# Norms over channels: per-tile chains replaced by a few gathered rows and a second product

### What is the reference?

```
def rms_norm(x, g):
    xf = x.astype(jnp.float32)
    return (xf * lax.rsqrt(jnp.mean(xf * xf, -1, keepdims=True) + LN_EPS)).astype(x.dtype) * g

def l2_normalize(x):
    xf = x.astype(jnp.float32)
    return (xf * lax.rsqrt(jnp.sum(xf * xf, -1, keepdims=True) + LN_EPS)).astype(x.dtype)
...
    q = (rms_norm(cq, q_norm) @ w_uq)...        # cq 256 channels
    kv = (rms_norm(ckv, kv_norm) @ w_ukv)...    # ckv 128 channels
...
    return (rms_norm(o, norm_g) * (1.0 - lam_init))...   # differential, heads of 64
...
    q = l2_normalize(q.reshape(b, t, DN_HEADS, DN_DK)) * (DN_DK ** -0.5)
    k = l2_normalize(k.reshape(b, t, DN_HEADS, DN_DK))
...
    return rms_norm(o.astype(px.dtype), norm_g)...       # delta rule, heads of 64
```

### What was edited?

One function, `normalise`, takes the place of both norm functions. Per chunk of rows it sums the squares of all tiles into 2, 4 or 8 rows of one bank (weights of 128 x 2, 4 or 8), takes one root and one reciprocal on those rows, and spreads them over the 128 channels with a second fp32 product per tile (2, 4 or 8 partitions deep), whose result VectorE reads from PSUM as it scales. The small matrices are loaded at the start of each phase. Four buffers hold squares where two did. In nd, one product of 128 columns per row tile adds the softmax totals where two per tile of channels did. The independent product's share is placed at twice as many or more points, with a smaller number at each. Each chunk is stored in one transfer of both tiles.

```diff
-C_ID, C_ONE, C_PERM, C_BLK, C_TRIF, C_TRIB, C_PAIR, C_STRICT, C_JOIN, C_N = 0, 1, 2, 3, 4, 5, 6, 8, 10, 15
+C_ID, C_ONE, C_PERM, C_SUM, C_TRIF, C_TRIB, C_PAIR, C_STRICT, C_JOIN, C_OVER, C_WIDE, C_N = 0, 1, 2, 3, 4, 5, 6, 8, 10, 15, 19, 21
+SUM_HEADS, SUM_GROUPS = 0, 32
...
-def normalise_columns(nc, m, l, name, out, tiles, ones, factor, mean, gain, chunks=CHUNKS, rate=4):
...
+def normalise(nc, m, l, name, x, js, rows, sum_at, group, over_at, mean, eps, gain, factor, rate, tot=None, first=0, branch=None):
+    chunks = [(at, width) for at, width in CHUNKS if at >= first * P]
+    n_c, n_j = len(chunks), len(js)
+    SQ, OVER = 4, (2, 3, 6)
+    fill = m.dense
+    fill.plan(2 * n_c * n_j, rate)
     with ExitStack() as st:
         sb = lambda n, s, d=F32: st.enter_context(nc.sbuf_tensor(f"{n}_{name}{l}", s, d))
+        sums = sb("sums", [P, 2 * MAPS * 2])
+        over = sb("over", [MAPS, 4, P])
+        sq = sb("sq", [P, SQ, 512])
+        inv = sb("inv", [MAPS, 2, 512])
+        gains = sb("gains", [P, 1])
+        with phase(nc, "const_in", "gain_in", "gained", "tot_sq", "squared", "summed", "rooted", "inverted", "spread", "scaled",
+                   "stored") as (
+                block, const_in, gain_in, gained, tot_sq, squared, summed, rooted, inverted, spread, scaled, stored):
+            groups = max(group(j) for j in js) + 1
             @block.sync
             def _(sp):
+                sp.dma_start(sums[:], m.d_const[:, C_SUM, 0:4 * MAPS] if sum_at == SUM_HEADS else
+                             m.d_const[:, C_SUM, SUM_GROUPS:SUM_GROUPS + 4 * MAPS]).then_inc(const_in, 16)
+                sp.dma_start(over[:, 0:groups], m.d_const[0:MAPS, over_at:over_at + groups]).then_inc(const_in, 16)
+                if branch is None:
+                    fill.load(sp)
+                    return
+                for half in range(2):
+                    sp.dma_start(gains[half * HD:(half + 1) * HD], m.d_bvec[l, gain:gain + HD].rearrange("(p a) -> p a", a=1)
+                                 ).then_inc(gain_in, 16)
+                for c, (at, width) in enumerate(chunks):
+                    fill.load(sp, 2 * n_j * c)
+                    sp.wait_ge(scaled, n_j * (c + 1))
+                    sp.dma_start(m.d_y[:, 2 * branch:2 * branch + 2, at:at + width], x[:, :, at:at + width]).then_inc(stored, 16)
                 fill.load(sp)
+                sp.wait_ge(stored, 16 * n_c)
             @block.gpsimd
             def _(pool):
+                n = 0
+                for c, (at, width) in enumerate(chunks):
+                    for j in js:
+                        if n >= SQ:
+                            pool.wait_ge(summed, n - SQ + 1)
+                        part = x[:, j, at:at + width]
+                        pool.tensor_tensor(sq[:, n % SQ, 0:width], part, part, ALU.mult).then_inc(squared, 1)
+                        n += 1
+                    fill.cut(pool, 2 * n_j * c)
                 fill.cut(pool)
             @block.tensor
             def _(pe):
+                pe.wait_ge(const_in, 32)
+                if tot is not None:
+                    pe.wait_ge(tot_sq, 1)
+                points = 0
+                def add(c):
+                    nonlocal points
+                    at, width = chunks[c]
+                    own = m.ps[0:rows, c % 2, 0:width]
+                    if c >= 2:
+                        pe.wait_ge(rooted, c - 1)
+                    for b in range(width // P if tot is not None else 0):
+                        pe.matmul(own[:, b * P:(b + 1) * P], tot[:, at // P + b, 0:rows], m.ident, start=b == 0, stop=False)
+                    for a, j in enumerate(js):
+                        n = c * n_j + a
+                        pe.wait_ge(squared, n + 1)
+                        pe.matmul(own, sums[:, (MAPS if sum_at == SUM_HEADS else 2) * a:][:, 0:rows], sq[:, n % SQ, 0:width],
+                                  start=a == 0 and tot is None, stop=a == n_j - 1).then_inc(summed, 1)
+                        points += 1
+                        fill.tensor(pe, points)
+                def wide(c):
+                    nonlocal points
+                    at, width = chunks[c]
+                    pe.wait_ge(inverted, c + 1)
+                    for a, j in enumerate(js):
+                        n = c * n_j + a
+                        if n >= len(OVER):
+                            pe.wait_ge(scaled, n - len(OVER) + 1)
+                        pe.matmul(m.ps[:, OVER[n % len(OVER)], 0:width], over[0:rows, group(j)], inv[0:rows, c % 2, 0:width],
+                                  start=True, stop=True).then_inc(spread, 1)
+                        points += 1
+                        fill.tensor(pe, points)
+                for c in range(n_c):
+                    add(c)
+                    if c:
+                        wide(c - 1)
+                wide(n_c - 1)
                 fill.tensor(pe)
             @block.scalar
             def _(act):
+                for c, (at, width) in enumerate(chunks):
+                    act.wait_ge(summed, n_j * (c + 1))
+                    if c >= 2:
+                        act.wait_ge(spread, n_j * (c - 1))
+                    act.activation(inv[0:rows, c % 2, 0:width], m.ps[0:rows, c % 2, 0:width], ACT.Sqrt, scale=1.0 / mean,
+                                   bias=m.eps[0:rows, 0:1] if eps else 0.0).then_inc(rooted, 1)
+                    fill.move(act, 2 * n_j * c)
                 fill.move(act)
             @block.vector
             def _(dve):
+                if tot is not None:
+                    dve.scalar_tensor_tensor(out=tot[:, first:], in0=tot[:, first:], scalar=HD * EPS, in1=tot[:, first:],
+                                             op0=ALU.mult, op1=ALU.mult).then_inc(tot_sq, 1)
+                if branch is not None:
+                    dve.wait_ge(gain_in, 32)
+                    dve.tensor_scalar(gains[:], gains[:], factor, None, ALU.mult).then_inc(gained, 1)
+                    dve.wait_ge(gained, 1)
+                def scale(c):
                     at, width = chunks[c]
+                    for a, j in enumerate(js):
+                        n = c * n_j + a
+                        dve.wait_ge(spread, n + 1)
+                        part = x[:, j, at:at + width]
+                        f = gains[:, 0:1] if branch is not None else gain(j)
+                        dve.scalar_tensor_tensor(out=part, in0=part, scalar=f, in1=m.ps[:, OVER[n % len(OVER)], 0:width],
+                                                 op0=ALU.mult, op1=ALU.mult).then_inc(scaled, 1)
+                for c, (at, width) in enumerate(chunks):
+                    dve.wait_ge(rooted, c + 1)
+                    own = inv[0:rows, c % 2, 0:width]
+                    dve.reciprocal(own, own).then_inc(inverted, 1)
+                    if c:
+                        scale(c - 1)
+                scale(n_c - 1)
...
         project(nc, m, l, T_MLA, 4, raw, CHUNKS, "pa")
-        normalise_columns(nc, m, l, "na", raw, [[0, 1], [2]], m.ones, None, lambda g: P * len(g),
-                          lambda j: m.vec[:, V_QN + j:V_QN + j + 1], rate=6)
+        normalise(nc, m, l, "na", raw, range(3), 2, SUM_GROUPS, lambda j: j // 2, C_WIDE, 1, True,
+                  lambda j: m.vec[:, V_QN + j:V_QN + j + 1], None, 2)
...
-        normalise_turned(nc, m, l, "nd", 2, y_t, tot, tiles[0], B_DFN, 1.0 - lam_init)
-def normalise_turned(nc, m, l, name, branch, y_t, tot, first, gain_at, factor):
...
+        normalise(nc, m, l, "nd", y_t, range(2), HEADS, SUM_HEADS, lambda j: j, C_OVER, HD, False, B_DFN, 1.0 - lam_init, 3,
+                  tot, tiles[0], 2)
 def convolve(nc, m, l, qkv):
...
         project(nc, m, l, T_DN, 6, qkv, CHUNKS, "pn")
         convolve(nc, m, l, qkv)
-        normalise_columns(nc, m, l, "nn", qkv, [[0], [1], [2], [3]], m.blocks, lambda j: HD ** -0.5 if j < 2 else 1.0,
-                          lambda g: 1, None)
+        normalise(nc, m, l, "nn", qkv, range(4), MAPS, SUM_HEADS, lambda j: j, C_OVER, 1, True,
+                  lambda j: HD ** -0.5 if j < 2 else 1.0, None, 2)
         turn_keys(nc, m, l, qkv, kv)
         decay_gates(nc, m, l, g)
         delta_rule(nc, m, l, qkv, kv, o, g)
-        normalise_turned(nc, m, l, "nh", 3, o, None, tiles[0], B_DNN, 1.0)
+        normalise(nc, m, l, "nh", o, range(2), HEADS, SUM_HEADS, lambda j: j, C_OVER, HD, True, B_DNN, 1.0, 3,
+                  None, tiles[0], 3)
...
-        const = sb("const", [P, 3, P])
-        m.ident, m.ones, m.blocks = const[:, 0], const[:, 1], const[:, 2]
+        const = sb("const", [P, 2, P])
+        m.ident, m.ones = const[:, 0], const[:, 1]
...
                 sp.dma_start(const[:, 0:2], d_const[:, C_ID:C_ID + 2]).then_inc(loaded, 16)
-                sp.dma_start(const[:, 2], d_const[:, C_BLK]).then_inc(loaded, 16)
-                sp.wait_ge(loaded, 32)
+                sp.wait_ge(loaded, 16)
...
     const[C_ID] = i == j
     const[C_ONE] = 1
```

(27 more changed lines are left out.)

### What did one profiled run look like?

How to read it: one execution, slowest core, us unless ns; L and a number is a source line. 1 busy time by engine, 2 the same in 40 slices (tenths; PEclk the granted TensorE clock), 3 DMA queues, 4 the chain that set the end, 5 groups by cost and what they waited for, 6 DMA issues and landing times. The chain is left out here.

```text
span 4291.7 us, 62661 instructions
## 1 busy us (share of the span) xinstructions
PE 3493.8 (81%) x25404; PEld 2717.9 (63%) x25404; DVE 1902.8 (44%) x2995; ACT 1119.0 (26%) x1970; POOL 1095.9 (26%) x1154
## 2 busy tenths in 40 slices
PE   5877888678869899998775887986779779889776
PEld 2765556466657777887561765665557567667665
DVE  3224542693455553104453224533962645551245
ACT  2202331581222212114202202321751222111330
POOL 1102101441134432225201102002530244433340
PEclk7978999799989999999897888998999889999898
DMA  4101002201021113336524101004110221214462
GB/s 176 45 32 40 7 27 89 55 23 62 29 66 55 58 39 112 117 117 205 194 93 178 45 32 46 7 24 125 29 40 34 67 66 53 61 46 142 160 231 90
DMA packets 202578, 334.38 MB, mean 78 GB/s; under 512 B 22976, under 2 KB 96448, under 8 KB 200640
## 3 DMA queue, kind: packets, MB, share of 16 engines
q1 hardware_dynamic: 173504, 283.34, 20.6%
q10 hardware_dynamic: 28800, 47.20, 3.0%
HBM read 249.45 MB, written 81.00 MB: 77 GB/s over the span
## 5 line engine op out<-in xcount | busy, mean ns | idle before, releaser
L89 PE MATMUL ps<-hh,wh_ds 128*128 128x512 f32 (+1 forms) x1600 | 667.6, 417 | 80.6 <-ACT out_ds L183 30.3
L90 PE MATMUL ps<-hl,wh_ds 128*128 128x512 f32 (+1 forms) x1600 | 607.0, 379 | 0.0
L91 PE MATMUL ps<-hh,wl_ds 128*128 128x512 f32 (+1 forms) x1600 | 605.4, 378 | 0.0
L89 PEld LDWEIGHTS ps<-hh,wh_ds 128*128 128x128 f32 x1600 | 313.1, 196 | 169.7 <-issue 49.6
L90 PEld LDWEIGHTS ps<-hl,wh_ds 128*128 128x128 f32 x1600 | 314.4, 197 | 59.2 <-issue 16.0
L91 PEld LDWEIGHTS ps<-hh,wl_ds 128*128 128x128 f32 x1600 | 312.9, 196 | 55.7
L196 POOL CAST wh_ds<-raw_ds 128x512 fp32r<-128x512 f32 x160 | 107.8, 674 | 759.8 <-PE ps L91 266.4
L183 ACT ACTIVATE out_ds<-ps 128x512 f32<-128x512 f32 (+1 forms) x200 | 110.4, 552 | 577.9 <-PE ps L91 528.2
L198 POOL TENSOR_TENSOR wl_ds<-raw_ds,wh_ds 128x512 fp32r<-128x512 f32 x160 | 212.5, 1328 | 12.8
L1035 DVE TENSOR_REDUCE nmx_d<-ps 128x1 f32<-128x1280 f32 (+1 forms) x144 | 194.0, 1366 | 41.1 <-PE ps L964 40.9
L2105 DVE TENSOR_TENSOR y_ag<-y_ag,gate_ag 128x512 f32<-128x512 f32 (+1 forms) x40 | 26.4, 659 | 408.0 <-ACT gate_ag L2087 408.0
(11 more groups left out here) (318 smaller groups left out, 7604.6 us busy)
## 6 DMA issues: line engine op xcount, KB each, us to landing
gate_sums<-out_ds ACTq DMA_DIRECT2D x160, 256.0 KB, 2.0
raw_ds<-in_d_wmerge SPq DMA_DIRECT2D x128, 256.0 KB, 2.7
logit_mg<-gate_sums SPq DMA_DIRECT2D x128, 256.0 KB, 3.2
w_mod<-in_d_wmod SPq DMA_DIRECT2D x12, 2048.0 KB, 20.1
R_dr<-decay_rows SPq DMA_DIRECT2D x80, 256.0 KB, 4.3
qk_da<-turned_qk SPq DMA_DIRECT2D x32, 320.0 KB, 7.0
q_raw_da<-turned_qk SPq DMA_DIRECT2D x288, 32.0 KB, 1.8
acc_ou<-merged SPq DMA_DIRECT2D x18, 512.0 KB, 5.0
```

The costliest lines, as they stand in the source:

```text
L89: pe.matmul(out, w_hi, x_hi, start=first, stop=False)
L90: pe.matmul(out, w_hi, x_lo, start=False, stop=False)
L91: return pe.matmul(out, w_lo, x_hi, start=False, stop=last)
```

### How fast was the old version?

| | us |
|---|---|
| median of 3 runs | 4287.34 |
| lowest, highest | 4285.74, 4314.54 |
| the profiled execution's own time | 4293.69 |
| its span | 4291.7 |
| mean granted TensorE clock | 0.909 of full |

### What did the forecast say?

VectorE was taken to bound nn, TensorE to be full mid-na and mid-nd. Per layer -5 -1.5 -1.5 +1 with some starts made about -6, in all -12 us: 4275 us, 8 times in 10 between 4253 and 4296.

### Faster or slower?

Slower: a run takes 1.6% more time than it did.

The changed kernel takes 4361.91 us (median of 4 runs) where the kernel before takes 4288.76 us (4 runs beside it): 1.0161 times as long, 95% interval 1.013 to 1.0193. It is 73 us slower.

The account below looks back on a forecast made before the run.

Parts of the forecast that it names:

- That VectorE bound the norm of queries and keys (nn), and TensorE would take over: In nn: about 25 us of VectorE's work go, TensorE becomes the limit, 50 us fall to about 45 per layer.
- The price of the second product: In the norm phases: each spreading product costs TensorE some 0.7 us, so twelve in nn add 8.5 us.
- That the sums stay as they were: In nn: 24 records of sums counted within TensorE's about 34 us, with no term for their new shape.
- The waits on squares in na: In na: waits of 14 us per layer shrink against 6 us of added products, 0 to 2 us less.
- The start, 1 us more for each phase: At each phase's start: loading the small matrices takes about 1 us beyond the wait for squares.
- The totals in nd: In nd: three quarters of 80 records (6.6 us busy) go, six products add 4 us; 1 to 2 us less.
- The strongest way to the other side: All eight phases: TensorE already bounds them; 54 products add 38 us, loads 8, totals save 10, giving 4323 us.

### Why was the prediction wrong?

The forecast was 4275 us, between 4253 and 4296, no change by over 1% likeliest. Measured were 4361.91 against 4288.76 us, 73 us slower. Main cause: TensorE, which also carries a share of independent work in these eight phases, got 62 more fp32 products (the second products, which spread the roots' reciprocals over the channels), and 62 old ones (the sums) became small in shape. Its busy time in the phases rose from 266 to 361 us. With the second products alone taken out, the changed kernel took 4293.3 us beside 4292.6 for the kernel before, a ratio of 1.0007 (0.9994 to 1.0021), and 69 us less than with them. The eight phases are 366 us of the kernel before, where the forecast had about 300.

**That VectorE bound the norm of queries and keys (nn), and TensorE would take over: right as a mechanism, wrong in what it leaves.** The forecast saw VectorE busy 9.9 of 10 us and took nn from 50 to about 45 us, with TensorE at 34 us for the work already there and 8.5 for the second products. VectorE did fall from 40.6 to 15.2 us. But the kernel before was close to balanced there: TensorE was busy 38.8 of 51 us, and rose to 59.9 of 68. nn became 17 us longer in layer 0 and 13 in layer 1.

**The price of the second product: the term that failed first.** It was set at 0.7 us, as a guess between two records at 0.19 and two at 0.557, and in the forecast's sum for the slow case it was counted 54 times, which leaves out those of the norm of the delta rule's output (nh). There are 62 (9 in the norm of the latents, na, and 12 in nn, of each layer; 6 in the differential norm, nd, and 6 in nh of layer 0, 4 each in layer 1). One of 512 columns takes 1.24 us and one of 256 some 0.8, which makes 69 us instead of 38. The larger part of that price stood in the trace before: a full-shaped fp32 product occupied 0.87 us there.

**That the sums stay as they were: wrong.** No term stood for them. A sum with 2 to 8 columns of weights takes 1.14 us where one with 128 takes 0.87. Giving the sums alone full shape (weights of 128 x 128) brought 19 us back (4342.6 us); giving it to sums and second products brought 39 (4322.8 us), although that multiplies 16 to 64 times as many weights. Where a small product stands between full ones, the full weights behind it are loaded only after it: the wait ahead of them is 0.76 us where it is 0.24 with full shapes. Placed back to back, three small products take 0.99 us each instead of 1.24, and the kernel with its small products in 44 such rows instead of 124 single ones takes 4328.3 us: the price is paid at each change of shape. The Trainium skill, "TensorEngine Tiling (Array Packing)", section Key Properties, says that changing the tiling mode drains the TensorE. The waits at each change of shape fit that, with about 0.37 us for a spreading product and 0.27 for a sum, entry and exit together; in which mode a product ran the profile does not show. At these measured prices the changes of shape cost 23 us for the 62 second products and 17 for the sums. A change of shape could be seen in the trace before: nd's products for the totals have 64 columns of weights, and the loads wait on both sides of them:

```profile
1003.25 0.19 PEld L91 LDWEIGHTS ps<-hh,wl_ds 128*128 128x128 f32 x1
1003.79 0.85 PEld L1318 LDWEIGHTS ps<-const,tot_da 128*64 128x64 f32 x16 [0.35 <-issue]
1004.82 0.30 PEld L1321 LDWEIGHTS ps<-sq_nd,const 128*128 128x128 f32 x2 [0.17 <-issue]
```

The finer placing of the independent work, two to three of its triples of fp32r products between small products, made it worst: 124 single small products, each with two changes of shape.

**The waits on squares in na: misread.** The forecast took 27.7 us of idle before the sums as TensorE's. That row adds the idle time of the product row and of the weight-load row of the same engine, and includes the start of the phase. The product row itself was idle 4.1 and 3.3 us inside na in the two layers, so there was little to win; it fell to 0.6 and 0. na, forecast at up to 2 us less, became 13.5 and 11.5 us longer, and nh, forecast at 1 us more, 14.8 and 1.9.

**The start, 1 us more for each phase: right.** It was 10 us over eight phases (21.5 to 31.7).

**The totals in nd: right in kind.** 80 records of 128 columns became 20 in layer 0, and nd is the one norm that came out even: +4.4 and -2.3 us.

**The strongest way to the other side, 4323 us, named the true mechanism.** It let TensorE bound all eight phases, but with the low price and count of the second product. With 62 products at 69 us, 17 for the sums' shape, 10 of start, less some 8 of totals (an estimate from the starts around them, 10.3 us before and 4.1 after, and the changes of shape that went with them), and 15 of idle, it would have been 4360. The rest, the clock's +20 and the tails' -17, nearly cancels.

What the clock did is shown and not separately tested: in na of layer 0 its granted mean was 0.84 after and 0.97 with full shapes, with TensorE busy nearly all the time in both. That 20 of the 95 us of busy time are the clock's is arithmetic on the records, not an experiment. Of what remains with full shapes (30 us over the kernel before), 16 are later starts, 41 busy time, less 26 of idle and tails.

### What carries over to other kernels?

When an engine at its limit is relieved by work on a second engine, add up the second one's whole phase first, in start-to-start spacings of its records: here it stood at 39 of 51 us, and 21 more us turned the gain into a loss. On TensorE, price a product with very few rows or columns of weights by its surroundings: between products of full shape it cost as much as the full one plus 0.27 to 0.37 us here. Padding such products to full shape gave 39 us back, and placing them back to back gave 34. Neither made the change pay (4322.8 and 4328.3 us beside 4292.6), and both at once were not tried.

### What did the runs show of the hardware?

- Fewer rows or columns of weights make an fp32 product of 512 columns no shorter: 0.87 us at 128 x 128, 0.99 at 2 x 128 in a row of three, 1.24 at 2 x 128 alone between full ones.
- The price of the change of shape does not shrink with the product: at 256 columns, at full clock, 0.45 us at 128 x 128 became 0.73 for a sum and 0.82 for a spreading product, again 0.28 and 0.37 more.
- The weight load itself is shorter with few columns and not with few rows: 82 ns for 128 x 2, 184 ns for 2 x 128 and 189 ns for 128 x 128 in the medians. The Trainium skill, "TensorE: Matmul & The Clock Gate", section LDWEIGHTS, says that columns count and rows do not. These agree in direction, but the time is not in proportion to the columns, as the section's formula has it: 2 columns still take 82 ns.
- The granted clock fell to its lower level (1.2 of 2.4 GHz) in the midst of a busy stretch. In the changed kernel's na TensorE was busy without a gap, its small products among full ones; one spreading product of 512 columns had taken 1.12 us and the next took 2.07:

```profile
364.63 1.12 PE L690 MATMUL ps<-inv_na,over_na 2*128 2x512 f32 x2
...
366.68 2.07 PE L690 MATMUL ps<-inv_na,over_na 2*128 2x512 f32 x2
```

  With small products back to back the same phase had 0.79 granted, with full shapes 0.97. What of the activity decides it was not tried.
